# Block norms: roots taken in columns by token and spread with products

## The diff under test

A sum of squares becomes columns: the squares are the stationary operand, a single column of ones the moving one, and the 256 sums lie on 128 partitions in 2 columns. Root and reciprocal work on these 128x2 tiles (128x14 and 128x2 for the heads). Two products per norm, the inverse column repeated as the stationary operand against the identity, write the row of inverses back to all partitions, into a PSUM bank from which VectorE scales. The layer norms' correction of the variance moves from ScalarE to VectorE, in columns. Norm 5 (behind the hyena stage's input) keeps the old form. The numbers and places of idle products change; in the last norm, some stand between the column sums.

```diff
@@ -356,7 +356,7 @@
         rstd = sb("rstd", [P, T])
-        rheads = rstd[0:32, :]
+        ncol, hcol = sb("ncol", [P, 4]), sb("hcol", [P, 2 * KT])
         gates = sb("gates", [P, 2, 24])
...
@@ -508,7 +509,7 @@
         hy_sin, SIN_GROUPS = [], (7, 8, 9)
-        plan_norm(6)
+        plan_norm(6, spread=7)
         sp_hi = Chunk(ring, dmas=0)
@@ -523,11 +524,11 @@
         sp_out, sp_y = plan_out()
-        plan_norm(6)
+        plan_norm(6, spread=3)
         ffn = [plan_ffn(0, adas)]
         adas += 24
 
-        plan_norm(0)
+        plan_norm(0, spread=6)
         df_w = [Chunk(ring) for _ in range(6)]
...
@@ -1186,50 +1188,82 @@
+            def clear(job):
+
+                job.open(pe)
+                mm(PS[job.b][:, :], zero[:], con[:, 0:2 * P].bitcast(BF16), True, False)
+
+            def by_token_sum(job, x, at, stop=False):
+
+                for qt in range(2):
+                    last = mm(PS[job.b][:, at + qt:at + qt + 1], x[:, qt * P:(qt + 1) * P], C("ones")[:, 0:1],
+                              False, stop and qt == 1)
+                return last
+
             def sum_squares(n):
 
                 job = norm_job[n][-1]
-                job.open(pe)
-                if n in (0, 5):
+                if n == 5:
+                    job.open(pe)
                     for k in range(KT):
                         pe.wait_ge(sq_tile, KT * n + k + 1)
                         last = mm(PS[job.b][:, 0:T], C("ones"), H[:, k, :], k == 0, k == KT - 1)
                     fill(job, last)
                     return
-                pe.wait_ge(norm_sums, summed(n))
-                mm(PS[job.b][:, 0:T], C("ones"), H[:, 0, :], True, False)
-                for k in range(4 if n == 2 else SOLO + 1, KT):
+                clear(job)
+                if n == 0:
+                    tiles = range(KT)
+                else:
+                    pe.wait_ge(norm_sums, summed(n))
+                    by_token_sum(job, H[:, 0, :], 0)
+                    tiles = range(4 if n == 2 else SOLO + 1, KT)
+                for k in tiles:
                     pe.wait_ge(sq_tile, KT * n + k + 1)
-                    last = mm(PS[job.b][:, 0:T], C("ones"), H[:, k, :], False, k == KT - 1)
+                    last = by_token_sum(job, H[:, k, :], 0, k == KT - 1)
+                fill(job, last)
+
+            def spread_inverse(n):
+
+                job = norm_spread[n]
+                job.open(pe)
+                pe.wait_ge(norm_inverse, n + 1 if n < 5 else n)
+                for qt in range(2):
+                    last = mm(PS[job.b][:, qt * P:(qt + 1) * P], ncol[:, qt:qt + 1].to_broadcast([P, P]), C("ident"))
                 fill(job, last)
 
             def sum_late(n):
 
                 _, dev, sq = norm_job[n]
                 dev.open(pe)
-                sq.open(pe)
+                clear(sq)
                 pe.wait_ge(norm_sums, summed(n, "dev"))
                 mm(PS[dev.b][:, 0:T], C("ones"), rstd[:], True, False)
+                by_token_sum(sq, rstd[:], 2)
                 pe.wait_ge(norm_sums, summed(n))
-                mm(PS[sq.b][:, 0:T], C("ones"), H[:, 0, :], True, False)
+                by_token_sum(sq, H[:, 0, :], 0)
                 centred_tile(pe, n, KT - 1)
                 fill(dev, mm(PS[dev.b][:, 0:T], C("ones"), X[:, KT - 1, :], False, True))
+                by_token_sum(sq, X[:, KT - 1, :], 2)
                 pe.wait_ge(sq_tile, KT * n + KT)
-                fill(sq, mm(PS[sq.b][:, 0:T], C("ones"), H[:, KT - 1, :], False, True))
+                fill(sq, by_token_sum(sq, H[:, KT - 1, :], 0, True))
 
             def sum_last():
 
                 _, dev, sq = norm_job[7]
                 dev.open(pe)
-                sq.open(pe)
+                clear(sq)
                 for k in range(KT):
                     if k == KT - 1:
+                        tile_ready(pe, last_spread, X_TILES[7], k)
+                        mm(PS[dev.b][:, 0:T], C("ones"), X[:, k, :], True, False)
+                        by_token_sum(sq, X[:, k, :], 2)
                         pe.wait_ge(norm_sums, summed(7, "dev"))
-                        mm(PS[dev.b][:, 0:T], C("ones"), rstd[:], True, False)
-                        tile_ready(pe, last_spread, X_TILES[7], k)
-                        fill(dev, mm(PS[dev.b][:, 0:T], C("ones"), X[:, k, :], False, True))
+                        fill(dev, mm(PS[dev.b][:, 0:T], C("ones"), rstd[:], False, True))
+                        by_token_sum(sq, rstd[:], 2)
                     pe.wait_ge(sq_tile, KT * 7 + k + 1)
-                    last = mm(PS[sq.b][:, 0:T], C("ones"), H[:, k, :], k == 0, k == KT - 1)
+                    last = by_token_sum(sq, H[:, k, :], 0, k == KT - 1)
+                    if k in (1, 3, 5):
+                        idle_products(6, 2)
                 fill(sq, last)
@@ -1454,11 +1488,11 @@
             def feed_forward(f, L, after={}):
-                L["y"][0].open(pe)
-                idle_products(4, 9)
                 for job in L["y"]:
-                    job.open(pe)
-                    mm(PS[job.b][:, :], zero[:], con[:, 0:2 * P].bitcast(BF16), True, False)
+                    clear(job)
+                spread_inverse(FFN_NORM[f])
+                L["gj"][0].open(pe)
+                idle_products(0, 5)
                 for n in range(FG):
...
@@ -1559,7 +1594,9 @@
             sum_squares(2)
-            idle_products(1, 8)
+            idle_products(1, 3)
+            spread_inverse(2)
+            idle_products(1, 5)
@@ -1573,25 +1610,31 @@
                 if t == 0:
-                    on_stat.open(pe)
+                    clear(on_stat)
                 pe.wait_ge(sq_ready, t + 1)
-                last = mm(PS[on_stat.b][:, 0:T], C("whole")[:, 32 - t:32 - t + P], H[:, t, :], t == 0, t == KT - 2)
+                last = by_token_sum(on_stat, H[:, t, :], 2 * t, t == KT - 2)
                 if t == KT - 2:
                     fill(on_stat, last)
 
             units(df_units, diff_specs(), 24, {2 * t + 6: lambda t=t: head_sum(t) for t in (5, 6)},
                   {2 * t + 6: lambda t=t: head_sum(t) for t in range(5)})
-            on_last.open(pe)
+            clear(on_last)
+
+            def spread_heads(j):
+
+                on_bc[j].open(pe)
+                for t in (2 * j, 2 * j + 1):
+                    pe.wait_ge(rh_ready, 2 if t == KT - 1 else 1)
+                    for qt in range(2):
+                        o = t % 2 * T + qt * P
+                        last = mm(PS[on_bc[j].b][:, o:o + P], hcol[:, 2 * t + qt:2 * t + qt + 1].to_broadcast([P, P]), C("ident"))
+                fill(on_bc[j], last)
+
+            spread_heads(0)
             pe.wait_ge(sq_ready, KT)
-            fill(on_last, mm(PS[on_last.b][:, 0:T], C("ones"), H[:, KT - 1, :]))
-            idle_products(1, 7)
-            pe.wait_ge(rh_ready, 1)
-            for j in range(4):
-                on_bc[j].open(pe)
-                for t in range(2 * j, min(2 * j + 2, KT - 1)):
-                    last = mm(PS[on_bc[j].b][:, t % 2 * T:(t % 2 + 1) * T],
-                              C("ident")[0:32, t:t + 1].to_broadcast([32, P]), rheads)
-                fill(on_bc[j], last)
+            fill(on_last, by_token_sum(on_last, H[:, KT - 1, :], 0, True))
+            for j in range(1, 4):
+                spread_heads(j)
@@ -1940,7 +1983,9 @@
-            idle_products(6, 18)
+            idle_products(6, 6)
+            spread_inverse(6)
+            idle_products(6, 4)
             pe.wait_ge(router_loaded, 16)
@@ -2167,6 +2212,7 @@
                 sum_last()
+                spread_inverse(7)
@@ -2204,16 +2250,16 @@
             def deviation(n):
+                job = norm_job[n][-1]
                 if n in (4, 6, 7):
-                    _, dev, sq = norm_job[n]
-                    sq.filled(act)
-                    act.activation(H[:, 1, :], PS[dev.b][:, 0:T], ACT.Square, scale=1.0 / 32).then_inc(norm_roots, 1)
-                    sq.emptied(act)
-                    root(rstd[:], rstd[:], D, C("ln_eps")).then_inc(norm_roots, 1)
+                    job.emptied(act)
+                    root(ncol[:, 0:2], ncol[:, 0:2], D, C("ln_eps")).then_inc(norm_roots, 1)
                     return
-                job = norm_job[n][-1]
                 job.filled(act)
-                root(rstd[:], PS[job.b][:, 0:T], D, C("ln_eps" if n >= 4 else "rms_eps")).then_inc(job.bank.free, 1)
+                if n == 5:
+                    root(rstd[:], PS[job.b][:, 0:T], D, C("ln_eps")).then_inc(job.bank.free, 1)
+                else:
+                    root(ncol[:, 0:2], PS[job.b][:, 0:2], D, C("rms_eps")).then_inc(job.bank.free, 1)
@@ -2268,9 +2314,15 @@
-            def head_root(job, n, rows=32):
+            def head_root(job, lo, hi):
+
                 job.filled(act)
-                root(rheads[0:rows, :], PS[job.b][0:rows, 0:T], n, C("rms_eps", rows)).then_inc(job.bank.free, 1)
```

(81 more changed lines are left out.)

## The program it belongs to

```python
def rms_norm(t, gain):
    tf = t.astype(jnp.float32)
    y = tf * lax.rsqrt(jnp.mean(tf * tf, axis=-1, keepdims=True) + NORM_EPS)
    return (y * gain.astype(jnp.float32)).astype(t.dtype)

# first block, twice: sparse mixer, then differential mixer
h = rms_norm(x, attn_norm[i]) * (1.0 + sc_a) + sh_a
x = x + g_a * mixer(h)
h = rms_norm(x, ffn_norm[i]) * (1.0 + sc_f) + sh_f
x = x + g_f * swiglu(h, ffn_w_gate[i], ffn_w_up[i], ffn_w_down[i])

# second block, twice: pool and latent attention + SwiGLU, then hyena + 8 experts (top 2)
h = layer_norm(alpha * h + g1 * y, ln_g[l, 0], ln_b[l, 0])
h = layer_norm(alpha * h + g2 * channel_mix(h * (1 + sc2) + sh2), ln_g[l, 1], ln_b[l, 1])
```

## Where the time went without the edit

| what | value |
|---|---|
| time, median of 3 (lowest, highest) | 2277.89 us (2277.78, 2282.64) |
| profiled execution, its span | 2282.25 us, 2280.5 us |
| granted TensorE clock, mean | 0.992; first of 40 slices 0.8, all others 0.9 or more |
| busy: PE, PEld, DVE, ACT, POOL | 2208.1, 1925.6, 1861.7, 1342.6, 69.1 us |
| chain that ended last, by engine | PE 83%, DVE 10%, DMA 3%, ACT 2%, issue 2%, SPq 1% |
| weight queue waiting for PE, 1290 to 2258 us | 563.7 us at one line, 309.7 us at another |

### Its profile

How to read it: one execution, slowest core, us unless ns; L and a number is a source line. 1 busy time by engine, 2 the same in 40 slices (tenths; PEclk the granted TensorE clock), 3 DMA queues, 4 the chain that set the end, 5 groups by cost and what they waited for, 6 DMA issues and landing times.

```text
span 2280.5 us, 31865 instructions
## 1 busy us (share of the span) xinstructions
PE 2208.1 (97%) x13040; PEld 1925.6 (84%) x13053; DVE 1861.7 (82%) x2353; ACT 1342.6 (59%) x1513; POOL 69.1 (3%) x103
## 2 busy tenths in 40 slices
PE   5999999999999999999999999999999999999997
PEld 3887999888999968999697888888888888888886
DVE  7966888875998667888765898889898888888897
ACT  3563433574434766433531777777777767777775
POOL 0000111000001000100000000000000000000000
PEclk8999999999999999999999999999999999999999
DMA  9745888624788615985543599999999999999991
GB/s 377 277 185 194 301 323 316 224 74 180 278 305 290 217 38 205 340 314 198 215 162 140 215 360 360 352 359 359 349 362 349 369 342 364 346 370 350 358 363 72
DMA packets 259039, 635.78 MB, mean 279 GB/s; under 512 B 9191, under 2 KB 21384, under 8 KB 258184
## 3 DMA queue, kind: packets, MB, share of 16 engines
q1 hardware_dynamic: 234376, 539.30, 65.2%
q0 software_dynamic: 24512, 94.38, 11.0%
HBM read 632.60 MB, written 1.05 MB: 278 GB/s over the span
## 4 chain that ended last, share of the span: by engine, by line
PE 83%; DVE 10%; DMA 3%; ACT 2%; issue 2%; SPq 1%; POOL 0%; ACTq 0%; DVEq 0%
PE ps L1172 81%; DVE wring_rounded L2830 3%; DVE aring L2857 2%; DMA aring<-in_ada_rows 2%; PE ps L2122 1%; DMA wring<-in_sp_w_in 1%; PE ps L1336 1%; DVE work L2830 1%; DVE X L2837 1%; DVE OT L2854 1%; SPq L1002 0%; ACT scr_rounded L2186 0%; PE ps L1311 0%; DVE H L2830 0%; DVE work_rounded L2830 0%
## 5 line engine op out<-in xcount | busy, mean ns | idle before, releaser
L2830 DVE TENSOR_TENSOR wring_rounded<-wring,scr_rounded 128x2048 fp32r<-128x2048 f32 (+1 forms) x314 | 568.9, 1840 | 78.4 <-ACT scr_rounded L2186 78.4
L2186 ACT ACTIVATE scr_rounded<-wring 128x2048 fp32r<-128x2048 f32 (+1 forms) x314 | 480.0, 1553 | 197.6 <-PE ps L1172 135.3
L1172 PE MATMUL ps<-wring_rounded,OT_rounded 128*128 128x512 f32 (+1 forms) x1184 | 317.2, 393 | 4.1 <-ACT OT_rounded L2193 1.9
L1172 PEld LDWEIGHTS ps<-wring_rounded,OT_rounded 128*128 128x128 f32 x1184 | 221.9, 190 | 50.1 <-ACT wring_rounded L2186 4.1
L2830 DVE TENSOR_TENSOR wring_rounded<-wring,H_rounded 128x2048 fp32r<-128x2048 f32 (+1 forms) x85 | 193.4, 2275 | 26.6 <-ACT H_rounded L2186 26.5
L2857 DVE CUSTOM_DVE_ANT_0 aring<-aring,F,vec 128x1024 f32<-128x1024 f32 x152 | 188.1, 1284 | 31.2 <-DMA aring<-in_ada_rows 30.3
L2830 DVE TENSOR_TENSOR wring_rounded<-wring,aring_rounded 128x2048 fp32r<-128x2048 f32 x84 | 192.4, 2291 | 16.1 <-ACT aring_rounded L2186 16.1
L2186 ACT ACTIVATE H_rounded<-wring 128x2048 fp32r<-128x2048 f32 (+1 forms) x85 | 162.4, 1910 | 61.3 <-issue 35.9
L2186 ACT ACTIVATE aring_rounded<-wring 128x2048 fp32r<-128x2048 f32 x84 | 161.2, 1919 | 57.8 <-PE ps L1172 57.8
L1172 PE MATMUL ps<-V_rounded,wring_rounded 128*128 128x256 f32 x1184 | 179.2, 286 | 4.6 <-DVE wring_rounded L2830 4.5
L1172 PE MATMUL ps<-work_rounded,F_rounded 128*128 128x256 f32 x1056 | 169.8, 283 | 0.0
(11 more groups left out here) (342 smaller groups left out, 3746.3 us busy)
## 6 DMA issues: line engine op xcount, KB each, us to landing
wring<-in_moe_gate SPq DMA_DIRECT2D x56, 2048.0 KB, 8.0
wring<-in_moe_up SPq DMA_DIRECT2D x56, 2048.0 KB, 8.8
wring<-in_moe_down SPq DMA_DIRECT2D x56, 2048.0 KB, 8.1
aring<-in_ada_rows POOLq DMA_DIRECT2D x88, 1024.0 KB, 7.9
wring<-in_ffn_w_gate SPq DMA_DIRECT2D x10, 2048.0 KB, 9.6
wring<-in_ffn_w_up SPq DMA_DIRECT2D x10, 2048.0 KB, 14.3
wring<-in_ffn_w_down SPq DMA_DIRECT2D x10, 2048.0 KB, 10.1
wring<-in_diff_w_in SPq DMA_DIRECT2D x6, 2048.0 KB, 15.2
```

Of the source, the lines that this page charges most:

```text
L1172: return pe.matmul(dst, lhsT, rhs, start=start, stop=stop, **kw)
L2186: return act.activation(dst, src, ACT.Copy, **kw)
L2830: return ve.tensor_tensor(dst, x, y, op)
```

## Forecast, written ahead of the run

The prediction took TensorE to bound the kernel almost from end to end, 83% of the span. Its terms, 3.3 + 2.7 + 1.7 - 0.2 = 7.5 us less, gave 2270.4 us, between 2266 and 2276.

## On the chip

Run time stayed within half a per cent, down by 0.29%.

The changed kernel took 2275.21 us (median of 8 runs, 2272.45 to 2279.49); the kernel before, in the runs beside it, 2282.61 us (8 runs, 2277.78 to 2284.81). The ratio is 0.9971 with a 95% interval of 0.996 to 0.9983, or 6.6 us less. The two traces together are called the pair.

The account below looks back on a forecast made before the run.

Parts of the forecast that it names:

- The main cause: TensorE waits at norms mostly for the 128x256 reciprocal, 1.75 us each; seven norms swap it for a 0.16 us one.
- The RMS norms 1 to 3: Norms 1, 2 and 3 trade wide root and reciprocal for small ones and the spread: about 0.9 us each, 2.7 us.
- Norm 0: The first norm waits for its conditions and its weights, so it was given no gain.
- The heads: Spread by 14 products, 3.28 us, becomes 32 shorter ones starting about two microseconds earlier: 1.7 us gained.
- the cost of the clears and column sums: Added clears and weight loads of the column sums, a few tenths, entered as 0.2 us lost.
- the layer norms 4, 6 and 7: Small operations and spread take 2.5 us where the last norm had 3.66: about 1.1 us gained each, 3.3 us together.
- a falling clock: Fewer idle products lower TensorE's clock, losing a few microseconds after each of six norms: 2288 us; slower had chance 0.05.

## Review

### Why the total came out as predicted, and one step did not

The forecast was 7.5 us less, from seven norms and the heads that no longer wait for a 1.75 us reciprocal on 128x256 equal rows. The medians fell by 7.4 us and the ratio says 6.6 us, so size and sign were right. The time forecast, 2270.4 us, was counted from an earlier median of the kernel before, 2277.89 us; beside the changed kernel that kernel took 2282.61 us, so the changed kernel's 2275.21 us lie 4.8 us above the forecast though the difference came out. The steps fared differently. They are judged on one traced execution of each kernel, the pair. Norms 0 to 3 are RMS norms, 4, 6 and 7 layer norms, 7 the last; the heads are the differential heads with a norm of their own. In the new form TensorE clears a bank, sums into one column per 128 tokens (the column sums) and, behind root and reciprocal, writes the inverses back to all rows (the spread); while it waits it runs idle products of a zero matrix.

**The main cause held: the wide reciprocals stood in TensorE's wait.** With nine unused 128x256 reciprocals put back ahead of the small ones and nothing else changed, the kernel took 2290.19 us, 15.0 us more than the changed kernel's 2275.21. That kernel is 8.6 us slower than the kernel before, whose runs beside it had a median of 2281.56. So in the new form it is worth about 15 us to keep them out of the wait, and the rest of that form, the spread and the column sums with what the clock does there, gives back about half. That nine times 1.75 us are 15.8 us is in part chance: in the trace norms 4, 6 and 7 lost 1.5 to 1.6 us each, the heads 3.2 us for their two, norms 0 and 1 almost nothing, and norms 2 and 3 lost 2.5 and 2.9 us, with the granted clock at 0.80 and 0.76 where it had been 1.00.

**The RMS norms 1 to 3, put at 0.9 us each, gave -0.05, 0.76 and 0.94 us.** Norm 1 gave nothing in the pair, where both kernels ran it mostly at half clock (0.60 before, 0.59 after, from the last residual adds to the first product). TensorE ran four products that clear banks between the sums and the spread, 1.87 us at this clock. The timeline of the changed kernel there:

```profile
207.24 1.54 PE L1174 MATMUL ps<-con,H 128*128 128x1 f32 x8 [0.24 <-ACT H L2250]
208.65 1.87 PE L1174 MATMUL ps<-con,zero 128*128 128x512 bf16 x4
210.31 1.06 PE L1174 MATMUL ps<-con,ncol 128*128 128x128 f32 x4
```

The small reciprocal was done at 209.29 us (start 209.12, 0.17 long), and the spread could not start before the clears. The clears alone are not the cause, as they stand there at full clock too, 1.10 us for the four. In one further trace of the kernel before, which kept the clock at 1.00, the stretch took 5.52 us (205.74 to 211.26), and in a kernel with the heads alone put back to rows, the same as the changed one up to there, 4.60 us at 1.00:

```profile
205.41 0.87 DVE L2878 SCALAR_TENSOR_TENSOR X<-ps,mod,X 128x256 f32<-128x256 f32 x2
...
210.01 0.47 PE L1175 MATMUL ps<-V_rounded,scr_rounded 128*128 128x256 f32 x1
```

So at full clock norm 1 gains the 0.9 us of the forecast, and at half clock nothing. Norm 2 shows the same: in three other traces of kernels with the same columns there the clock was 0.69 to 0.83 between the last add and the first product and the time 5.15 to 5.66 us, against 4.79 us in the changed trace and 5.54 in three traces of the kernel before. Norm 0 was put at nothing and gave 0.16 us.

**The heads, put at 1.7 us, gave 1.44 us in the pair of traces**, and 1.2 us against a kernel in which the heads alone were put back to rows (7.23 to 6.01 us from the last unit to the first product).

**The step that failed is the cost of the clears and column sums, put at a few tenths, 0.2 us, for the whole kernel.** Because of it the layer norms 4, 6 and 7, put at 1.1 us each, 3.3 us together, gave 0.73, 0.76 and -1.80 us, together -0.3 us. Behind the sums they gained what was forecast or more. The timeline of norm 4, before and after, has the last residual add, the first read of the sums and the first scaled tile:

```profile
884.25 0.48 DVE L2837 SCALAR_TENSOR_TENSOR X<-ps,mod,X 128x256 f32<-128x256 f32 x1 [0.41 <-PE ps L1172]
...
886.43 0.38 ACT L2210 ACTIVATE H<-ps 128x256 f32<-128x256 f32 x1 [0.79 <-PE ps L1172]
...
889.70 0.42 DVE L2830 TENSOR_TENSOR X<-X,rstd 128x256 f32<-128x256 f32 x1
```

```profile
876.06 0.48 DVE L2887 SCALAR_TENSOR_TENSOR X<-ps,mod,X 128x256 f32<-128x256 f32 x1 [0.19 <-PE ps L1174]
...
878.84 0.16 DVE L2883 TENSOR_SCALAR ncol<-ps 128x2 f32<-128x2 f32 x1 [1.83 <-PE ps L1174]
...
880.77 0.42 DVE L2880 TENSOR_TENSOR X<-X,ps 128x256 f32<-128x256 f32 x1 [0.55 <-PE ps L1174]
```

From the read to the scaled tile 3.27 us became 1.93, in norm 6 the same, and in the last norm 3.66 us (2268.74 to 2272.40) became 2.45 (2263.75 to 2266.20). The sums ahead of the read gave it back: 2.18 us became 2.78 in norm 4 and the same in norm 6, and in the last norm, from the first residual add, 7.79 us became 10.80. Norm 3, an RMS norm, has no deviations to sum, and there the like stretch went from 1.72 to 1.63 us, which points to the added column sums of the deviations.

Two things make up these last 3.0 us. The granted clock fell to 0.50, the 1.2 GHz level, among the column sums, and the products behind took twice as long (1.20 us for two that had taken 0.59). Over the sums of this norm the clock was 0.74 to 0.79 in all three traces with columns and 2 idle products, and 1.00 in all four with rows. With 4 idle products in place of 2 between the sums the clock stayed at 1.00 up to the read, the sums took 9.14 us, the whole stretch to the scaled tile 11.59 us and the kernel 2273.41 us. By this comparison about 1.7 us went with the clock, and the other 1.35 us with the longer row of products, idle ones included, at full clock. In the four traces that have this norm in rows the whole stretch took 11.40 to 11.74 us; with columns and 2 idle products it took 13.25 us, 13.53 us with the heads put back to rows, and 14.77 us with the wide reciprocal in it (13.0 without its 1.75 us). With this norm alone in rows the kernel took 2273.07 us.

The prediction named a falling clock as its strongest way to be wrong and priced six norms with it. In the changed trace it fell for longer than before at the router, where the experts are chosen, and in the last norm, and not for longer in the other norms.

Of TensorE's two levels, the Trainium skill says on its page "TensorE: Matmul & The Clock Gate", section "What's actually happening", that the low one is the default and that activity lifts it. The trace agrees on the two levels, 0.50 and 1.00.

**What hid the miss.** The norms and the heads together gave 2.9 us in the pair of traces, not 7.5. Another 2.2 us came from condition rows that landed earlier, 1.1 us from the stage between norms 1 and 2, for no cause that was shown, and 1.3 us from a clock that did not fall behind the heads; a longer fall at the router took 1.5 us. None of these was in the forecast. The early landing also appears in one of three traces of the kernel before, and in all five of the changed kernel and its variants. Behind the heads the clock fell in all three traces of the kernel before (64 products in 8.88 to 9.35 us) and in none of the five (8.02 us), not even with the heads in rows, so that gain goes with the change by a way not shown. A part of the agreement is luck, and how large a part is not settled.

### What to carry to other kernels

A reciprocal on equal rows is paid per column (0.16 us on 2 columns, 0.24 on 14, 1.75 on 256), so take it where each value stands once, and count what it costs to spread the result again and what other work stands in the spreading engine's queue. Look at the granted clock behind every stretch in which long products become one-column ones: in the last norm 2 idle products more at each of three places gave back 1.7 us, more than the 1.2 us saved behind the sums. When runs scatter by more than the change is worth, compare stretches between the same two events in several traces, and check that the stretches add up to the result.

### What was not expected of the hardware

TensorE's clock fell although its record was fuller. In the 7 us ahead of the fall in the last norm it was busy for 6.77 us, in the last 5 of them with 8 one-column products (0.95 to 1.05 us) and 2 idle products (0.59 us) per pair of tiles; the kernel before was busy for 5.68 of the like 7 us, with 128x256 products in place of the one-column ones, and kept the clock to the end of its sums. So busy time in a record of one-column products did not tell that the clock would hold.

A VectorE `tensor_tensor` on 128x2 took 0.16 us, on 128x256 0.42 us, the reciprocal 0.16 and 1.75 us: over 254 columns that is 1.0 ns a column for the one and 6.3 ns for the reciprocal. The Trainium skill's page "VectorE: DVE Perf Modes", section "The TRN2 errata", gives an fp32 `tensor_tensor` add as (N+151)/0.96 ns and has it exact at 512 and 2048 columns. Worked out for 256 columns, an estimate from that page, this is 424 ns; the trace of the kernel before has 414 to 427 ns on `rstd`.

The same code met the low clock in one execution and not in the next. The windows view from 206 to 216 us, over norm 1, of the changed kernel and then of the kernel with its heads put back, which is the same up to there:

```profile
206.00:216.00 10.00, 9.36 (x42) 6.51 (x43) 5.74 (x16) 5.13 (x12) 0.00 (x0) 0.66 0.57 213
```

```profile
206.00:216.00 10.00, 9.76 (x74) 8.39 (x74) 6.92 (x18) 6.64 (x13) 0.00 (x0) 1.00 0.59 213
```

The granted clock is 0.66 in one and 1.00 in the other, and in the same 10 us TensorE runs 42 products or 74; the second execution is 0.85 us ahead there.
